# Half loads of the input and the first weights in turn, a later sum of squares in the attention layers, and a last norm in pairs with four output transfers

### What is the reference?

```python
def rms_norm(x, g):
    xf = x.astype(jnp.float32)
    y = xf * lax.rsqrt(jnp.mean(xf * xf, axis=-1, keepdims=True) + EPS_2) * g.astype(jnp.float32)
    return y.astype(x.dtype)

def second_block(x, ...):
    for i in range(DEPTH_2):
        h = rms_norm(x, attn_norm[i])
        ...                                   # mix: diff, latent, dilated or diff attention of h
        x = x + mix
        x = x + swiglu(rms_norm(x, ffn_norm[i]), f_w_gu[i], f_w_out[i])
    return rms_norm(x, final_norm)
```

### Which lines change?

The input and the first weight unit are loaded in halves by turns (x first half, unit 0 first half, x second half, unit 0 second half), and ACT and DVE take them up in that order. In `diff_stage` PE's `hand.total` moves behind two parts of unit 1, `final_total` moves one part on, and DVE's first split of unit 2 moves ahead of `hand.rstd`. The last norm is a stage of its own: ACT squares pairs of blocks and multiplies them by the gain as the additions come in, a square root on one element stands ahead of them, PE sums into bank 4, and DVE multiplies pairs by the reciprocal, each of which SP sends in a transfer of its own (0.25 MB).

```diff
@@ diff_stage
             def pe_(pe):
                 project_first(pe, POST_PH, U, t0, "T", hts, hand)
-                hand.total(pe)
                 part(pe, 1, 0)
                 part(pe, 1, 1)
+                hand.total(pe)
+                part(pe, 1, 2)
                 if l == 0:
                     hand.final_total(pe)
-                part(pe, 1, 2)
                 part(pe, 1, 3)
@@
                 hand.reduce(dve)
                 if l == 0:
                     hand.sums(dve)
+                split_part(dve, POST_PH, U + 2, 0)
                 hand.rstd(dve, t0)
-                split_part(dve, POST_PH, U + 2, 0)
                 split_part(dve, POST_PH, U + 2, 1)
@@ mixer_stage
             def act_(act):
-                for i in range(4):
-                    mix.hi(act, i)
-                split_act(act, PRE_PH, 0)
+                mix.hi(act, 0)
+                mix.hi(act, 1)
+                act.wait_ge(s_half, 16)
+                act.activation(w_hi[:, 0, 0:UW // 2], ring[:, 0, 0:UW // 2], ACT.Copy).then_inc(pre_hi, 1)
+                mix.hi(act, 2)
+                mix.hi(act, 3)
+                act.wait_ge(pre_in[0], 16)
+                act.activation(w_hi[:, 0, UW // 2:UW], ring[:, 0, UW // 2:UW], ACT.Copy).then_inc(pre_hi, 1)
                 split_act(act, PRE_PH, 1)
@@
             def dve_(dve):
-                for i in range(4):
-                    mix.lo(dve, i)
-                split_dve(dve, PRE_PH, 0)
+                mix.lo(dve, 0)
+                mix.lo(dve, 1)
+                split_part(dve, PRE_PH, 0, 0)
+                mix.lo(dve, 2)
+                mix.lo(dve, 3)
+                split_part(dve, PRE_PH, 0, 1)
                 split_dve(dve, PRE_PH, 1)
@@
                 sp.dma_start(xt[:, 0:4, :], x[:, 0:4, :]).then_inc(s_x, 16)
+                sp.dma_start(ring[:, 0, 0:UW // 2], pre[0, :, 0:UW // 2]).then_inc(s_half, 16)
                 sp.dma_start(xt[:, 4:8, :], x[:, 4:8, :]).then_inc(s_x2, 16)
-                loads(PRE_PH, pre, 0, 2)(sp)
+                sp.dma_start(ring[:, 0, UW // 2:UW], pre[0, :, UW // 2:UW]).then_inc(pre_in[0], 16)
+                loads(PRE_PH, pre, 1, 1)(sp)
@@ the end
+        def last_stage(x0):
+            def pe_(pe):
+                for i in range(4):
+                    pe.wait_ge(s_lsq, i + 1)
+                    for k in (2 * i, 2 * i + 1):
+                        mm = pe.matmul(bank[4][:, 0:S], ones, sq[:, k, :], start=(k == 0), stop=(k == KB - 1))
+                mm.then_inc(s_ltot, 1)
+            def gains_(act, i):
+                for k in (2 * i, 2 * i + 1):
+                    ins = act.activation(y[:, k, :], xt[:, k, :], ACT.Copy, scale=g("final2", k))
+                ins.then_inc(s_lgain, 1)
+            def act_(act):
+                act.activation(root[:, 0:1], eps2[:, 0:1], ACT.Sqrt)
+                for i in range(4):
+                    act.wait_ge(s_evac, x0 + i + 1)
+                    act.activation(sq[:, 2 * i:2 * i + 2, :], xt[:, 2 * i:2 * i + 2, :], ACT.Square).then_inc(s_lsq, 1)
+                    gains_(act, i)
+                act.wait_ge(s_ltot, 1)
+                act.activation(root[:, :], bank[4][:, 0:S], ACT.Sqrt, bias=eps2[:, 0:1], scale=1.0 / D).then_inc(s_lrt, 1)
+            def dve_(dve):
+                dve.wait_ge(s_lrt, 1)
+                dve.reciprocal(rstd[:, :], root[:, :]).then_inc(s_lrs, 1)
+                dve.wait_ge(s_lrs, 1)
+                for i in range(4):
+                    dve.wait_ge(s_lgain, i + 1)
+                    o = y[:, 2 * i:2 * i + 2, :]
+                    dve.tensor_tensor(o, o, rstd[:, :].unsqueeze(1).to_broadcast([P, 2, S]), ALU.mult).then_inc(s_lout, 1)
+            def sp_(sp):
+                for i in range(4):
+                    sp.wait_ge(s_lout, i + 1)
+                    sp.dma_start(out[:, 2 * i:2 * i + 2, :], y[:, 2 * i:2 * i + 2, :]).then_inc(s_out_of[i], 16)
+                for i in range(4):
+                    sp.wait_ge(s_out_of[i], 16)
...
-        n_last = norm_stage("last", xts, [area(k, 1) for k in range(KB)], ("final2", 0), D, eps2, src_wait, none)
-        def last_sp(sp):
-            norm_ready(sp, n_last)
-            sp.dma_start(out, blocks(area(0, 8))).then_inc(s_out, 16)
-            sp.wait_ge(s_out, 16)
+        last_stage(h_a)
```

More of the change, by code:

```diff
@@ L203, in program @@
         s_eps = sem("eps_set")
+        s_half = sem("first_half_unit_loaded")
         pre_in = [sem(f"pre_in{i}") for i in range(R)]
@@ L224, in program @@
         s_sig = sem("ffn_sigmoid")
-        s_out = sem("out_written")
         block = ctx.enter_context(nc.Block())
@@ L3070, in between_models @@
             stage(act=act_, dve=dve_)
+        y = blocks(area(24, 8))
+        s_out_of = [sem(f"out_written{i}") for i in range(4)]
+        s_lsq, s_lgain, s_ltot, s_lrt, s_lrs, s_lout = (sem("last_" + n) for n in ("squared", "gained", "summed", "root", "rstd", "scaled"))
+        def last_stage(x0):
[31 more added lines that the diff above has]
+                    sp.wait_ge(s_out_of[i], 16)
+            stage(pe=pe_, act=act_, dve=dve_, sp=sp_)
         oa_, ob_, oc_ = rounded("a_out", 40, 48, False), rounded("b_out", 44, 52, False), rounded("c_out", 52, 60, False)
@@ L3089, in program @@
             h_a = ffn_stage(l, h_f, ("attn", 8 * l + 8) if l < 3 else None, eps2)
-        src_wait = after_tiles(h_a)
-        n_last = norm_stage("last", xts, [area(k, 1) for k in range(KB)], ("final2", 0), D, eps2, src_wait, none)
-        def last_sp(sp):
-            norm_ready(sp, n_last)
-            sp.dma_start(out, blocks(area(0, 8))).then_inc(s_out, 16)
-            sp.wait_ge(s_out, 16)
-        stage(sp=last_sp)
+        last_stage(h_a)
         @block.sync
```

### What did one profiled run look like?

One profiled execution on the slowest core, in us unless ns is written; L12 is line 12 of the kernel. 1 busy time (PEld: TensorE's weight loads), 2 busy tenths in 40 slices (PEclk: granted clock), 3 DMA queues, 4 the chain that ended last, 5 costly groups with the idle time before them and its releaser, 6 DMA issues.

```text
span 2613.3 us, 51507 instructions
## 1 busy us (share of the span) xinstructions
PE 2568.4 (98%) x20480; PEld 2118.5 (81%) x20480; DVE 1441.0 (55%) x2925; ACT 1017.0 (39%) x1807; POOL 0.2 (0%) x4
## 2 busy tenths in 40 slices
PE   7999999999999999999999999999999999999998
PEld 7997555655565556559999979999999999989998
DVE  6753233323333332348766767667666676677665
ACT  5442111211121112135644556444444544556443
POOL 0000000000000000000000000000000000000000
PEclk9999999999999999999999999999999999999999
DMA  6456999999999999983355433555443345543552
GB/s 267 162 200 266 420 429 429 429 427 429 429 428 428 429 429 428 429 339 130 137 182 181 169 125 119 186 180 178 146 146 130 130 178 179 177 143 124 184 180 93
DMA packets 64350, 665.90 MB, mean 255 GB/s; under 512 B 7136, under 2 KB 7392, under 8 KB 8416
## 3 DMA queue, kind: packets, MB, share of 16 engines
q1 hardware_dynamic: 64224, 664.11, 64.4%
HBM read 663.04 MB, written 1.05 MB: 254 GB/s over the span
## 4 chain that ended last, share of the span: by engine, by line
PE 96%; DVE 2%; ACT 1%; issue 1%; DMA 0%; SPq 0%; DVEq 0%; ACTq 0%
PE bank L2790 18%; PE bank L286 17%; PE bank L287 17%; PE bank L288 17%; PE bank L2808 9%; PE bank L2780 5%; PE bank L2851 2%; PE bank L2797 2%; PE bank L558 1%; PE bank L768 1%; PE bank L788 1%; PE bank L1283 1%; PE bank L2821 0%; PE bank L439 0%; PE bank L429 0%
## 5 line engine op out<-in xcount | busy, mean ns | idle before, releaser
L262 DVE TENSOR_TENSOR w_lo<-ring,w_hi 128x1024 fp32r<-128x1024 f32 (+1 forms) x488 | 575.1, 1217 | 187.1 <-ACT w_hi L255 186.4
L286 PE MATMUL bank<-ht_hi,w_hi 128*128 128x256 f32 x2112 | 606.1, 287 | 0.0
L255 ACT ACTIVATE w_hi<-ring 128x1024 fp32r<-128x1024 f32 (+1 forms) x488 | 488.7, 1046 | 300.6 <-PE bank L288 285.9
L287 PE MATMUL bank<-ht_lo,w_hi 128*128 128x256 f32 x2112 | 598.2, 283 | 0.0
L288 PE MATMUL bank<-ht_hi,w_lo 128*128 128x256 f32 x2112 | 598.1, 283 | 0.0
L286 PEld LDWEIGHTS bank<-ht_hi,w_hi 128*128 128x128 f32 x2112 | 405.8, 192 | 13.9 <-issue 13.1
L287 PEld LDWEIGHTS bank<-ht_lo,w_hi 128*128 128x128 f32 x2112 | 406.0, 192 | 0.8 <-issue 0.7
L288 PEld LDWEIGHTS bank<-ht_hi,w_lo 128*128 128x128 f32 x2112 | 405.8, 192 | 0.0
L2983 DVE TENSOR_SCALAR big<-bank,big 128x64 f32<-128x64 f32 x256 | 61.0, 280 | 328.3 <-PE bank L2797 328.3
L2790 PE MATMUL bank<-ring,big 128*64 128x256 f32 x2048 | 235.1, 382 | 0.1
L2790 PE MATMUL bank<-moe_w,big 128*64 128x256 f32 x2048 | 235.1, 382 | 0.0
(11 more groups left out here) (392 smaller groups left out, 4006.4 us busy)
## 6 DMA issues: line engine op xcount, KB each, us to landing
ring<-post SPq DMA_DIRECT2D x213, 1024.0 KB, 4.8
ring<-wgu SPq DMA_DIRECT2D x64, 2048.0 KB, 14.1
moe_w<-wgu SPq DMA_DIRECT2D x64, 2048.0 KB, 15.8
big<-wdn SPq DMA_DIRECT2D x32, 2048.0 KB, 18.0
moe_w<-wdn SPq DMA_DIRECT2D x32, 2048.0 KB, 16.6
ring<-pre SPq DMA_DIRECT2D x28, 1024.0 KB, 4.8
ring<-post SPq DMA_DIRECT2D x3, 768.0 KB, 4.0
con<-consts SPq DMA_DIRECT2D x1, 1635.5 KB, 14.5
```

The lines of the kernel that those rows point to most:

```text
L255: act.activation(w_hi[:, u % SR, cs], ring[:, u % R, cs], ACT.Copy).then_inc(ph.hi, 1)
L262: dve.tensor_tensor(w_lo[:, u % SR, cs], ring[:, u % R, cs], f32(w_hi[:, u % SR, cs]), ALU.subtract).then_inc(ph.lo, 1)
L286: pe.matmul(out, wh, xh, start=start and k == k0, stop=False, **kw)
L287: pe.matmul(out, wh, xl, start=False, stop=False, **kw)
```

### What were the times without the change?

| | |
|---|---|
| median of 3 runs | 2614.94 us (2614.38 to 2615.12) |
| the profiled execution's own time | 2615.11 us |
| its span, first to last instruction | 2613.3 us |
| PE busy | 2568.4 us, 98% of the span |
| DVE, ACT busy | 1441.0 us (55%), 1017.0 us (39%) |
| HBM traffic | 663.04 MB read, 254 GB/s over the span |

### What was predicted before the run?

The prediction took PE, 96% of the chain, as the bound. Start 2.3, layer 0 1.5, layer 3 5.6 and end 2.6 sum to 12.0 us off 2615.11: 2603.1 us, range 2601.2 to 2606.9.

### Did it help?

Change in run time: -0.43%.

| | before | after |
|---|---|---|
| median of 5 runs | 2614.94 us (2613.94 to 2617.32) | 2603.97 us (2602.26 to 2604.36) |
| ratio | | 0.9957, 95% interval 0.9946 to 0.9967 |
| the profiled execution and its span | 2615.11, 2613.3 us | 2602.26, 2600.4 us |
| mean granted clock of PE | 0.995 | 0.998 |

The interval of the ratio is −14.1 to −8.6 us of 2614.94, so the total alone can't tell the two apart. The pair of profiled executions differs by 12.9 us, 2 us more than the medians.

The account below looks back on a forecast made before the run.

Parts of the forecast that it names:

- What bounds the kernel: Whole kernel: PE makes 96% of the chain, so edits gain from its idle time, slow clock, or head and tail.
- The start: Half loads by turns let PE start at 11.05 instead of 13.55, 0.2 lost at unit 3: 2.3 us, bounds 0.2 to 3.8.
- the rival of a late half: Unit 0's first half lands late, or the slow stretch lengthens: start gives 1.0 or less, 2604.5 to 2605.3 us; chance 0.12.
- The slow stretch: PE's first matmuls at 1.2 GHz spacing, 3.2 us before; its length unknown, costing 1.3 or giving up to 1.5 us.
- Layer 0: Attention of layer 0: the later total finds its sum ready, so the 1.42 wait goes: 1.5 us, bounds 0.8 and 1.6.
- The sign to look for: Layer 3's unit 2 starts 2.3 + 1.5 + 5.6 = 9.4 us earlier, at 2287.5.
- Layer 3: Attention of layer 3: later total saves 2.83 of wait and 2.8 of slow clock: 5.6 us, bounds 2.8 and 5.7.
- the clock falls anyway: Rival: PE's clock still falls in layer 3 despite the moved total, costing 2.8 us: 2605.9 us; chance 0.13.
- The end: Last norm and output: products in pairs save 0.8, four transfers land sooner: 2.6 us, bounds 1.9 and 2.9.
- the last quarter then needs 1.45 + 0.61 = 2.05: Last 0.25 MB output transfer: fixed 1.45 (3.9 for 1 MB less 2.45 for its bytes) plus 0.61, so 2.05 us.
- Gain returned: Rival: attention stages give half of 7.1 us back at later waits for DVE: 2606.7 us; chance 0.08.
- experts slower: Rival: the experts' weight transfers fall behind, each per cent costing 9 us over some 32 experts; 2620.4 us at 1.9%; chance 0.02.

Follow-up runs that it names:

- all_third: The changed kernel once more, only an empty line added, on the chip of the filler runs: 2603.52 us, ratio 0.9963 to the kernel before.
- start_only: The kernel before with only the start's edits, halves of input and first weight unit loaded by turns: 2611.89 us, ratio 0.9996.
- fill_l3: The kernel before with six throwaway matmuls in layer 3's wait for its total, nothing moved: 2612.97 us, ratio 0.9995.
- l3_only: The kernel before with the total moved later and the first split ahead of `rstd`, in layer 3 only: 2610.23 us, ratio 0.9984.

### Why the prediction came out as it did

- **What bounds the kernel** held. PE's sum ahead of the end comes 11.27 us earlier in the profiles, the very sum of what PE's waits, clock and first start gave up to there.
- **The start** had the wrong limit and so the wrong size: 2.3 forecast, 1.95 at `seq(0)` in the pair of profiles, 1.3 over all traces. PE starts at 11.25 against 11.05 forecast, and unit 3 was next, as it said. What failed is the base of "2.50 us earlier": 13.55 was taken as the kernel's start, and it is the latest of seven (mean 12.5). In that one execution landings set the start; in the others ACT's own work does, and the change saves the 1.6 us of ACT's `hi` for x's second half. The half landed before ACT was free for it in six traces of seven, which the prediction had only as its bound of 0.3 more; the rival of a late half has the 0.53 of `all_third`. `seq(0)` waits 0.5 in `start_only` and 0.4 in `all_third`, and in the other five not by an amount that the list of waits has. The slow stretch at the start was rightly called unknown (2.9 to 5.5 us over the traces), but the granted clock of before at 14 to 16 us is 1.00, so that this is the 1.2 GHz level is read from the spacing alone. Added up, the prediction's own terms bound the start by −0.2 (2.3 − 1.2 − 1.3) and 4.1 (2.3 + 0.3 + 1.5), not by 0.2 and 3.8.
- **Layer 0**, forecast 1.5: the wait of 1.42 is gone and no new one came at units 2 and 3. Layer 0 is 1.6 shorter in the traces with the long stretch of low clock and 2.2 in the two with the short one, after among them, where the shorter stretch is a matter of the execution. The medians give 2.7, with an interval that holds 1.5.
- **Layers 1 and 2**, which the prediction put at nothing: 1.6 us less in the pair and, over six traces on either side, 1.4. The sign to look for, layer 3's unit 2 9.4 us earlier, came out as 11.27, and most of the difference is here.
- **Layer 3**, forecast 5.6: 5.56 in the pair, with the clock row at 1.00 as said, and the rival "the clock falls anyway" did not come true in any trace: it fell in none of the nine with the total moved. The wait is 2.9 and the clock 2.7. But the step "the clock falls before" was read from one execution as if it were the kernel. It fell in three of four, which makes layer 3 worth 4.6 on the mean of the four (76.46 − 71.84); the medians put the clock's share at 1.2 (`fill_l3`) and the whole of layer 3 at 4.0 (`l3_only`). The same doubt stood in the prediction for the changed kernel only, where it was not needed.
- **The end**, forecast 2.6: 1.63 in the profiles, 1.3 by medians. The products are 0.86 (forecast 0.8). The term that failed is "the last quarter then needs 1.45 + 0.61 = 2.05": it took 3.0, so the transfers give 0.77 and not 1.85. Taking the bytes' time off a large transfer left a fixed part that was too small. A transfer of 0.25 MB took 2.6 (the first of the four), one of 0.5 MB 2.6 to 2.7, one of 1 MB 3.9, so up to 0.5 MB the time hardly hangs on the bytes. The bound from the row of 256 KB, 2.8, was the nearest. The estimate of 2.6 by the Trainium skill ("DMA: Bandwidth & Descriptors", section "Anatomy of one DMA — SWDGE (gpsimd) path"), for another path, is the first quarter's time here; the last quarter had three ahead of it and took 3.0, and the 1 MB took 3.9, less than the 4.4 of the same estimate.
- **Gain returned, experts slower**: neither shows. By the totals a return of a few us could hide in the intervals, but in the traces nothing comes back at a later wait, and the experts' end moves by 1.87 against the 1.95 with which PE came to `seq(0)`.
- **The sum.** 12.0 forecast, 10.97 measured. Added up from the means of the traces: start 1.3, layer 0 1.8, layers 1 and 2 1.4, layer 3 4.6, end 1.6, together 10.7. So the start, layer 3 and the end were each put 1.0 too high, and 1.7 came where the forecast had nothing or too little. That the sum lies so near is in part luck: misses of 3 us one way and 1.7 the other. The pair of profiles (12.9) is larger than the medians because before's execution had the latest start and the full fall in layer 3, and after's the short stretch of low clock in layer 0.

Open: what decides, in one execution, whether the clock falls after a wait of 1.7 or 2.8 us or with no wait at all; and whether the moved total of layer 0 is the cause of the 1.6 us in layers 1 and 2.

### What carries over to other kernels?

Here PE paid for a wait of 2.8 us twice, once for certain and once, for the clock, in a share of the executions; count that second payment at its share, from several traces, not at what one trace shows. Where such a wait can't be taken away, throwaway matmuls in it, just short of its length, can pay: they gave 2.3 us here. Lay several traces side by side by the distance between two marks; a gain in a part that no edit touches shows there, and so does a first event that was late in one trace only. The price of a small transfer is that of the nearest small transfer in the trace, not of a large one less its bytes.

### What did the hardware show that was not expected?

- After one and the same wait the granted clock falls to 0.50 (1.2 GHz) in some executions and stays at 1.00 in others: 2.8 us in layer 3, three traces of four; 1.7 us in layer 1, eight of the twelve in which it isn't filled. After the 3.0 us at the experts' end it fell in twelve of twelve. Near 218 us it fell in six of fourteen with PE busy throughout. In the three sets of runs of the kernel before, executions with a mean granted clock of 0.994 took 2615.6 us or more, those with 0.996 or 0.997 took 2612.4 or less.
- In thirteen traces of thirteen the clock fell in layer 1 or at layer 2's end and never at both, 500 us apart.
- Four output transfers of 0.25 MB issued 0.6 us apart take 2.6, 2.8, 3.0 and 3.0 us, and two of 0.5 MB (2.6 and 2.7) end the kernel 0.25 us earlier than the four.
